# First weights, first decay rows, keys and offsets landed one stage early in a kept SBUF tile

**Profiler page.** How to read it: one execution, slowest core, us unless ns; L and a number is a source line. 1 busy time by engine, 2 the same in 40 slices (tenths; PEclk the granted TensorE clock), 3 DMA queues, 4 the chain that set the end, 5 groups by cost and what they waited for, 6 DMA issues and landing times. The chain is left out here.

```text
span 1624.0 us, 25312 instructions; the slowest of 8 cores (1610.4 to 1624.0 us)
## 1 busy us (share of the span) xinstructions
PE 1404.2 (86%) x9740; PEld 1288.9 (79%) x9740; DVE 1068.7 (66%) x1939; ACT 887.5 (55%) x1498; POOL 190.3 (12%) x256
## 2 busy tenths in 40 slices
PE   2569999999879999971499999999999689699997
PEld 1269999999878888860499989989989588588885
DVE  2627777777744988885367766767756555776664
ACT  4415565555536889984266666666666335622222
POOL 0000000000000000000334333334233100000000
PEclk9879999999979999995599998999989799799999
DMA  8333444444242222201531004014010184077672
GB/s 257 117 109 107 159 159 159 159 160 148 83 155 78 72 83 91 81 17 24 177 101 55 13 14 137 12 29 121 17 48 1 49 301 156 31 236 259 241 250 112
DMA packets 70760, 185.96 MB, mean 115 GB/s; under 512 B 12576, under 2 KB 35760, under 8 KB 67440
## 3 DMA queue, kind: packets, MB, share of 16 engines
q1 hardware_dynamic: 59744, 158.00, 30.3%
q10 hardware_dynamic: 10896, 26.33, 4.5%
HBM read 162.72 MB, written 21.58 MB: 113 GB/s over the span
## 5 line engine op out<-in xcount | busy, mean ns | idle before, releaser
L456 PE MATMUL p_ps_d<-u_hi,p_w_hi 128*128 128x396 f32 (+3 forms) x672 | 209.4, 312 | 32.5 <-DVE p_w_lo L323 32.5
L456 PE MATMUL p_ps_d<-u_hi,p_w_lo 128*128 128x396 f32 (+3 forms) x672 | 207.6, 309 | 0.0
L456 PE MATMUL p_ps_d<-u_lo,p_w_hi 128*128 128x396 f32 (+3 forms) x672 | 206.8, 308 | 0.0
L1731 DVE TENSOR_TENSOR d_xs<-d_ps_x,d_level 128x512 fp32r<-128x512 f32 (+1 forms) x192 | 118.3, 650 | 78.9 <-PE d_ps_x L1573 78.6
L1904 ACT ACTIVATE d_tt<-d_ps_x 128x512 fp32r<-128x512 f32 (+1 forms) x192 | 110.3, 574 | 88.0 <-PE d_ps_x L1585 87.4
L456 PEld LDWEIGHTS p_ps_d<-u_hi,p_w_hi 128*128 128x128 f32 x672 | 127.3, 189 | 32.9 <-DVE p_w_lo L323 32.5
L999 PE MATMUL l_ps_d<-u_hi,l_w_hi 128*128 128x256 f32 (+3 forms) x448 | 141.3, 315 | 11.9 <-DVE l_w_lo L323 11.9
L999 PE MATMUL l_ps_d<-u_hi,l_w_lo 128*128 128x256 f32 (+3 forms) x448 | 135.4, 302 | 0.0
L999 PE MATMUL l_ps_d<-u_lo,l_w_hi 128*128 128x256 f32 (+3 forms) x448 | 134.9, 301 | 0.0
L1585 PE MATMUL d_ps_x<-d_xs,d_ut 128*128 128x256 f32 x720 | 124.0, 293 | 9.7 <-DVE d_xs L1731 9.7
L456 PEld LDWEIGHTS p_ps_d<-u_hi,p_w_lo 128*128 128x128 f32 x672 | 127.6, 190 | 0.2
(11 more groups left out here) (314 smaller groups left out, 3430.3 us busy)
## 6 DMA issues: line engine op xcount, KB each, us to landing
m_raw<-in_w_up SPq DMA_DIRECT2D x43, 512.0 KB, 5.8
p_raw<-in_w_in SPq DMA_DIRECT2D x32, 512.0 KB, 4.5
p_ada_w<-in_w_ada SPq DMA_DIRECT2D x16, 1024.0 KB, 5.9
l_raw<-in_w_in SPq DMA_DIRECT2D x32, 512.0 KB, 3.9
merge_raw<-in_w_up SPq DMA_DIRECT2D x21, 512.0 KB, 5.9
m_raw<-in_w_down SPq DMA_DIRECT2D x20, 512.0 KB, 3.7
a_ada_w<-in_w_ada SPq DMA_DIRECT2D x8, 1024.0 KB, 15.9
d_rbt<-decay_scratch SPq DMA_DIRECT2D x60, 128.0 KB, 4.2
```

Source lines behind the costliest of these rows:

```text
L456: mm = e.matmul(ps_d[no % 3][:, 0:width], wt[:, slot, k, :], u[:, k, c0:c0 + width], start=(i == 0), stop=(i == 3 * KT - 1))
L1731: e.tensor_tensor(by_two(xs[place_of(rnd, half)], n), by_two(of4(ps_x[place_of(rnd, half)]), n), spread(level_mask[:, s:s + n // 2, l, :]) ...
```

**Old kernel.**

| | us |
|---|---|
| median of three runs | 1626.32 (1624.51 to 1630.09) |
| profiled execution, its own time | 1625.84 |
| its span, slowest core | 1624.0 (the others 1610.4 to 1621.5) |
| TensorE matmul busy | 1404.2 (86%) |
| VectorE, ScalarE busy | 1068.7 (66%), 887.5 (55%) |
| first DMA issued in `project` | 89.05 |
| first DMAs issued in `rg_lru` | 455.79 |
| first DMA issued in `deltanet` | 764.28 |
| TensorE's wait for its first weights in `project` | 32.5 |
| TensorE's wait for its first weights in `rg_lru` | 11.9 |
| TensorE's waits at the start of `deltanet`: first keys, first masked factor | 32.5, 21.6 |

**Task.**

```python
u = modulate(rmsnorm(h, g_pre_mix[l]), m_c[0], m_c[1], m_x[0], m_x[1], n_ctx)
q, k, v, z, a, b, xl, yl, mg = jnp.split(u @ w_in[l], split_at, axis=-1)
y_dn = gated_deltanet(q, k, v, z, a, b, dn_conv[l], dn_a_log[l], dn_dt_bias[l], dn_onorm[l], n_ctx)
y_lru = rg_lru(xl, yl, lru_conv[l], lru_conv_b[l], lru_w_rg[l], lru_b_rg[l], lru_w_ig[l], lru_b_ig[l], lru_lambda[l], n_ctx)
g_dn, g_lru = jnp.split(jax.nn.sigmoid(mg + b_merge[l]), 2, axis=-1)
mix = (g_dn * (y_dn @ w_branch_dn[l]) + g_lru * (y_lru @ w_branch_lru[l])) @ w_out[l]
h = h + gate_rows(rmsnorm(mix, g_post_mix[l]), m_c[2], m_x[2], n_cur)
...
f = jax.nn.gelu(f_gate) * f_val   # ConvFFN
```

**Change tried.** A tile `w_raw` of three weight blocks is kept in SBUF for the whole kernel; it replaces the rings of raw weights of `project` and `rg_lru` and the tile that the merge's first weights land in. At the end of its DMA program, `norm_and_modulate` loads the first three blocks of `project` into it and waits for them; `project` does so for `rg_lru`, and `rg_lru` loads the first decay rows, the keys of the context and two offset masks of the delta stage. `rg_lru` splits its first weight ahead of its small lambda computation. In `deltanet` the other first loads are issued in another order, most of them by SyncE in place of ScalarE, and the mask sums on VectorE move from before the first `window` into `first_u`. Two tiles of the first stage share their memory with two others, and its `halo` load waits for the first sum.

```diff
@@ -173,8 +173,8 @@
...
         rs = sb("a_rs", [P, UN])
-        ut = sb("a_ut", [P, 2, UN])
-        halo = sb("a_halo", [P, UN])
+        ut = sq
+        halo = acc
         ps_ss = ctx.enter_context(nc.psum_tensor("a_ps_ss", [P, 4, 512], F32))
@@ -195,8 +195,10 @@
...
                 ada.load(e, i, io["w_ada"][i])
+            e.wait_ge(sum_mm, 1)
             e.dma_start(halo[:], io["halo"]).then_inc(halo_in, 16)
             e.dma_start(sh.core[:], io["core"]).then_inc(core_in, 16)
+            land_next(e, sh, (io["w_ab"], io["w_in"][BLK_K], io["w_in"][BLK_Q]), sem("a_next_in"))
             e.wait_ge(core_in, 16)
@@ -310,7 +312,7 @@
...
     slot, raw = n % w.slots, n % w.raw_slots
-    e.wait_ge(w.loaded[raw], 16 * (n // w.raw_slots) + 16)
+    wait(e, w.loaded[raw], 16 * (n // w.raw_slots + 1 - w.landed))
@@ -329,10 +331,10 @@
...
-    def __init__(self, nc, sh, ctx, tag, slots, raw_slots, raw=None):
+    def __init__(self, nc, sh, ctx, tag, slots, raw_slots, raw=None, landed=0):
         sb = lambda n, of, d: ctx.enter_context(nc.sbuf_tensor(f"{tag}_{n}", [P, of, KT, P], d))
         sems = lambda n, of: [sh.sem(f"{tag}_w_{n}{i}") for i in range(of)]
-        self.slots, self.raw_slots = slots, raw_slots
+        self.slots, self.raw_slots, self.landed = slots, raw_slots, landed
         self.hi, self.lo = sb("w_hi", slots, F32R), sb("w_lo", slots, F32R)
@@ -341,10 +343,24 @@
...
         raw, before = n % self.raw_slots, n - self.raw_slots
+        if before < 0 and self.landed:
+            return
         if before >= 0:
...
+    def all_split(self, e, jobs):
+
+        for n in range(jobs - self.raw_slots, jobs):
+            e.wait_ge(self.lo_ok[n % self.slots], n // self.slots + 1)
+
+
+def land_next(e, sh, blocks, landed):
+
+    for i, block in enumerate(blocks):
+        e.dma_start(sh.raw[:, i], block).then_inc(landed, 16)
+    e.wait_ge(landed, 16 * len(blocks))
+
@@ -352,7 +368,7 @@
...
         sem = sh.sem
-        w = WeightSlots(nc, sh, ctx, "p", 4, 3)
+        w = WeightSlots(nc, sh, ctx, "p", 4, 3, (sh.raw, [sem(f"p_loaded{i}") for i in range(3)]), landed=1)
         AHEAD = w.slots - 1
@@ -439,6 +455,8 @@
...
                     e.dma_start(ada_w[:], io["w_ada"][ADA_FIRST + i]).then_inc(ada_in, 16)
+            w.all_split(e, len(JOBS))
+            land_next(e, sh, [io["w_in"][b] for b in (BLK_XL, BLK_YL, BLK_MG)], sem("p_next_in"))
@@ -917,7 +935,7 @@
...
         sem = sh.sem
-        w = WeightSlots(nc, sh, ctx, "l", 4, 3)
+        w = WeightSlots(nc, sh, ctx, "l", 4, 3, (sh.raw, [sem(f"l_loaded{i}") for i in range(3)]), landed=1)
         W = OWN0 + OWN
@@ -978,6 +996,17 @@
...
+            w.all_split(e, len(JOBS))
+            first_in = sem("l_first_in")
+            for half in range(2):
+                for d in range(2):
+                    row = d * HEADS + half
+                    e.dma_start(sh.first_rows[half][:, 2 * d:2 * d + 2].rearrange("p c n -> p (c n)"),
+                                sh.grow_d[row:row + 1, 0:2 * P].broadcast_to([P, 2 * P])).then_inc(first_in, 16)
+            e.dma_start(sh.first_keys, sh.k_d[0:2].rearrange("h p n -> p h n")[:, :, 0:N_CTX]).then_inc(first_in, 16)
+            e.dma_start(sh.first_off, io["off"][:, 2:4]).then_inc(first_in, 16)
+            e.wait_ge(first_in, 16 * 6)
+
         @block.gpsimd
@@ -1022,6 +1051,7 @@
...
         def _(e):
+            low_weight(e, w, 0)
@@ -1097,7 +1127,6 @@
...
             e.memset(mask[:], 0.0).then_inc(mask_ok, 1)
-            low_weight(e, w, 0)
             for m in range(TURNS):
@@ -1119,6 +1148,7 @@
...
         def _(e):
+            high_weight(e, w, 0, mm_ok, 0)
             e.wait_ge(lam_v, 1)
@@ -1185,7 +1215,6 @@
...
-            high(0)
             for m in range(TURNS):
@@ -1366,8 +1395,7 @@
...
-        off_in, masks_in, first_keys, first_off, first_masks = (
-            sem(f"d_{x}") for x in ("off_in", "masks_in", "first_keys", "first_off", "first_masks"))
+        off_in, masks_in, first_masks = (sem(f"d_{x}") for x in ("off_in", "masks_in", "first_masks"))
         keys_in = [sem(f"d_keys_in{i}") for i in range(2)]
@@ -1408,7 +1436,7 @@
...
         def rows_loaded(rnd, half):
-            return 16 * sum(len(rows_of(r, h)) for r in range(rnd + 1) for h in range(2)
+            return 16 * sum(len(rows_of(r, h)) for r in range(1, rnd + 1) for h in range(2)
                             if place_of(r, h) == place_of(rnd, half) and (r < rnd or h >= half))
@@ -1428,19 +1456,23 @@
...
                 two = lambda x: x[2 * p:2 * p + 2].rearrange("h p n -> p h n")
-                at = 0 if p else N_CTX
-                e.dma_start(kt[:, p % 2, :, at:], two(sh.k_d)[:, :, at:]).then_inc(keys_in[p % 2], 16)
+                e.dma_start(kt[:, p % 2], two(sh.k_d)).then_inc(keys_in[p % 2], 16)
+                if p == 0:
+                    for lo, hi in ((0, 4), (4, 9)):
+                        e.dma_start(off[:, lo:hi], io["off"][:, lo:hi]).then_inc(off_in, 16)
+                    e.dma_start(level_mask[:, 2:], io["level"][:, 2:]).then_inc(masks_in, 16)
+                    load_rows(e, 1, 1)
+                    load_rows(e, 1, 0)
+                    e.dma_start(strict[:], io["strict"]).then_inc(masks_in, 16)
                 for dst, src in ((qt[:, p % 2], sh.q_d), (zs[:, p % 2], sh.z_d), (krow[:, p % 2].rearrange("p h c n -> p h (c n)"), sh.krow_d),
...
-            e.dma_start(kt[:, 0, :, 0:N_CTX], sh.k_d[0:2].rearrange("h p n -> p h n")[:, :, 0:N_CTX]).then_inc(first_keys, 16)
-            load_rows(e, 0, 1)
-            load_rows(e, 0, 0)
             load_pair(0)
...
                 for half in (1, 0):
-                    load_rows(e, rnd, half)
+                    if rnd > 1:
+                        load_rows(e, rnd, half)
@@ -1464,7 +1496,9 @@
...
-                e.wait_ge(rb_in[place_of(rnd, half)], rows_loaded(rnd, half))
+                if rnd:
+                    e.wait_ge(rb_in[place_of(rnd, half)], rows_loaded(rnd, half))
+                rows = rbt[place_of(rnd, half)] if rnd else sh.first_rows[half]
@@ -1475,7 +1509,7 @@
...
                     of = sh.gcol[:, c:c + 2, g:g + 1] if got[x + 1][2] != c else sh.gcol[:, c, g:g + 2].unsqueeze(2)
-                    y = e.tensor_tensor(dec[place_of(rnd, half)][:, x:x + 2], rbt[place_of(rnd, half)][:, x:x + 2], of.broadcast_to([P, 2, P]), ALU.subtract)
+                    y = e.tensor_tensor(dec[place_of(rnd, half)][:, x:x + 2], rows[:, x:x + 2], of.broadcast_to([P, 2, P]), ALU.subtract)
                 y.then_inc(diff_ok[half], 1)
@@ -1535,14 +1569,12 @@
...
             def keys_by_keys(rnd, half):
-                if rnd == 0:
-                    e.wait_ge(first_keys, 16)
-                else:
+                if rnd:
                     e.wait_ge(keys_in[parity(rnd)], 16 * (pair(rnd) // 2 + 1))
...
                 for x, (hd, c) in enumerate(products(rnd, half)[0]):
-                    kc = key_of(rnd, hd, c)
+                    kc = key_of(rnd, hd, c) if rnd else sh.first_keys[:, hd, c * P:c * P + P]
                     mm = e.matmul(q(ps_x[place_of(rnd, half)], x), kc, kc, start=True, stop=True)
@@ -1688,14 +1720,13 @@
...
-                if rnd == 0:
-                    e.wait_ge(first_off, 16)
                 if rnd == 1:
...
                 mask = 0 if own(rnd) else 2 + mask_set(rnd, half)
+                bound = off[:, mask:mask + n // 2] if rnd else sh.first_off
                 e.wait_ge(diff_ok[half], rnd + 1)
-                e.tensor_tensor(by_two(dec[place_of(rnd, half)], n), by_two(dec[place_of(rnd, half)], n), spread(off[:, mask:mask + n // 2]),
+                e.tensor_tensor(by_two(dec[place_of(rnd, half)], n), by_two(dec[place_of(rnd, half)], n), spread(bound),
                                 ALU.min).then_inc(dd_ok[half], 1)
@@ -1710,14 +1741,24 @@
...
+            def first_masks_turned():
+
+                e.wait_ge(first_masks, 16)
+                e.tensor_tensor(base[:], level_mask[:, 0], level_mask[:, 1], ALU.add).then_inc(base_ok, 1)
+                e.wait_ge(base_ok, 1)
+                e.tensor_tensor(base[:], base[:], sh.ident.unsqueeze(1).broadcast_to([P, LEVELS, P]), ALU.subtract).then_inc(base_ok, 1)
+                e.wait_ge(base_ok, 2)
+                turn_masks(e, 0, 2, turned)
+                e.wait_ge(turned, 2)
+
             def first_u(rnd, half):
...
                 s = mask_set(rnd, half)
-                e.wait_ge(unit_ok[half], rnd + 1)
-                if rnd == 0:
-                    e.wait_ge(turned, 2)
+                if (rnd, half) == (0, 1):
+                    first_masks_turned()
                 if rnd == 1:
                     e.wait_ge(turned_rest, 2)
+                e.wait_ge(unit_ok[half], rnd + 1)
@@ -1875,12 +1916,6 @@
...
                 exponents(0, half)
-            e.wait_ge(first_masks, 16)
-            e.tensor_tensor(base[:], level_mask[:, 0], level_mask[:, 1], ALU.add).then_inc(base_ok, 1)
```

(17 more changed lines are left out.)

**Outcome.** Run time went down by 1.1%.

| | before | after |
|---|---|---|
| median, us | 1625.63 (1624.51 to 1630.09, 4 runs) | 1606.42 (1605.43 to 1614.13, 4 runs) |
| ratio, 95% interval | | 0.9887 [0.9851, 0.9923] |
| profiled execution, its own time and span | 1625.84, 1624.0 | 1614.13, 1612.3 |

What follows compares the result with a forecast made beforehand. The prediction took TensorE standing still at three stage starts as the time to save: 5.0 us in `project`, 5.0 in `rg_lru` and 12 to 14 in `deltanet`, together 22 to 24 us, giving 1603 us, range 1597 to 1610.

Steps and rivals of the forecast that it cites:

- three starts of stages at which TensorE stood still: Starts of `project`, `rg_lru` and `deltanet`: TensorE waits there, and starting earlier saves 22 to 24 us in sum.
- `project`, forecast 5.0 us less: Start of `project`: with the first block in place, TensorE starts at about 91.5 us instead of 96.45.
- `rg_lru`, forecast 5.0 us less: Start of `rg_lru`: first split no longer behind the lambda chain, so TensorE starts at 458.2 us instead of 463.25.
- the lambda chain, now about 2 us later: In `rg_lru`: the chain comes about 2 us later, behind the first split, and nothing needs it at once.
- `deltanet`, forecast 12 to 14 us less: Start of `deltanet`: rows, keys and offsets already there, so TensorE starts at 778 to 780 us instead of 792.33.
- the first masks were taken at the 9.4 us to landing: Start of `deltanet`: first masks, issued at about 764.7 us, take 9.4 us to landing, so 774.
- the 4 to 6 forecast: In `deltanet`: masks to first factor product takes 4 to 6 us, was 6.2, as two steps are done ahead.
- The loads moved into the stages before: Loads moved to earlier stages fall where DMA queues are nearly idle and end before those stages do; no size given.
- the way to a slower kernel: `deltanet` second-round loads in one queue land some 20 us late, first masks too; near 1632 us; chance of slower 0.03.
- The sum, forecast 22 to 24 us: Whole kernel: the savings at the three stage starts add to 22 to 24 us, giving 1603 us.
- each start passes through to the end whole: After the starts: TensorE stays busy almost without a break in `project`, so its 5.0 us stays; all savings summed whole.

**Why the prediction was right, and where it was off.**

The measured time fell from 1625.63 to 1606.42 us; the forecast was 1603, within 1597 to 1610, from three starts of stages at which TensorE stood still. The main cause of the gain is the one that it named: data for the next stage is in SBUF when the stage begins. The largest part is the delta stage: from its first work to its first factor product it took 24.8 us before and 11.3 after, in the mean of eight cores. With its first rows, keys and offsets loaded inside the stage again it took 22.2 us, and with them landed early but its other loads and its mask sums in their old places 13.5.

- `project`, forecast 5.0 us less: the first dense product came at 95.4 us and comes at 90.7, 4.6 less. With those blocks loaded inside the stage again it came at 95.8. Right, and the cause is the landing alone. The 5.0 us were read from core 0, whose first block was among the slowest: the eight cores waited 3.8 to 5.1 us for it.
- `rg_lru`, forecast 5.0 us less: 7.5 us from the stage's first work to the first product became 2.4. Right. Both parts of the change are needed: with the weights landed but the lambda chain first it was 7.5 us, with the split first but the weights late 6.4. The profile before showed only the chain as what VectorE and ScalarE waited for; the DMA ended only about 1 us ahead of it, at 3.3 to 4.7 us from issue when the block is loaded there again, and the chain at 5.1.
- The step that missed here: the lambda chain, now about 2 us later, was said to be needed by nothing at once. The stage from its first product to its end grew from 300.5 to 301.3 us, and with the chain first again it was 300.5. The early landing for the delta stage may have a share in it as well: without it the length was 300.8. With both in place it was 301.2 to 301.4 in four other variants. How the 0.9 us divides stays open, as the cores scatter by as much.
- `deltanet`, forecast 12 to 14 us less: 13.5 in the mean. That the number fits is in part luck, as two terms of this step were off and offset each other. The start before was read from core 0, the longest of the eight: four cores took 26.3 to 27.8 us and four 22.0 to 23.1. And the first masks were taken at the 9.4 us to landing of the same core; in the mean of the cores it was 7.9 us before and 7.2 after (5.5 to 8.3). From the masks to the product it was 3.9 to 5.3 us, at the lower end of the 4 to 6 forecast. So the product came 10.6 to 11.9 us into the stage, where the forecast had 13.5 to 15.5; core 0 gained 17.1 us, and the four quick cores 10.1 to 12.4. The Trainium skill says, in "DMA: Bandwidth & Descriptors", Queues, rings and completion order, that the semaphore increment of a transfer lands only after every earlier write of the same DMA engine, across its queues. By that rule the masks' completion has to follow the writes queued ahead of it. The traces lean that way (7.9 and 8.1 us in the mean of the cores in the two kernels with rows and first keys in the same stage, 7.1 to 7.3 in three without), but after the change the masks landed later on three of the cores, and no run here separates the rule from a plain lack of bandwidth.
- The loads moved into the stages before were said to fall where the DMA queues are nearly idle, and to end before those stages do. The first half held for the delta stage's loads alone: on core 2 of the kernel before, the DMA engines were busy for 0.07 of the time from 690 to 700 us, but for 0.51 from 50 to 60 us and 0.36 from 415 to 435, where the blocks for `project` and `rg_lru` are loaded now. These blocks took 9 to 11 us to landing there. The second half was right: they were in place over 20 us before they were needed, and neither the first stage nor `project` grew by anything that shows.
- The moved mask sums were counted inside those 12 to 14 us. With them before the windows again the distance was 13.3 us, so they are worth 1.9 (from the masks to the product 6.4 us on every core, with them moved 3.9 to 5.3). The new order of the other loads showed no gain, and no loss either: the way to a slower kernel, a second round that waits for its rows, did not come, as the stage from the factor product on went from 502.0 to 502.9 us.
- The sum, forecast 22 to 24 us and measured 19.2: the starts give 4.6 + 5.1 + 13.5 = 23.2 us in the mean of the cores, so none of them is missing. The step that was too large is that each start passes through to the end whole. Some 2 us went in the stretches behind them (0.9 in `rg_lru`, 0.8 after the factor product, 0.3 from the merge on): the mean span of the profiled execution fell by 21.2 us, from 1616.6 to 1595.4, once the 4.4 us of a lower clock on two cores are taken off. The three later executions had a mean core of 1596.8 to 1600.2 us, 1598.4 together, and a slowest one 5 to 7 us above it, as before (7.4). The kernel before had mean cores of 1616.5, 1617.5 and 1618.4 us in three other executions in which every core kept a mean clock of 0.927 or more, so by these executions the mean fell by some 19 us, as the time did. Where the rest of the 23.2 us lies is open, as they have a span and a clock for each core but no trace. Stretches of one kernel differ by more than that from core to core: in one variant the delta stage from the factor product on took 498.8 us on one core, with a granted clock of 0.94 from 760 to 1000 us, and 511.6 on another, with 0.88.

On the landing itself: the Trainium skill ("DMA: Bandwidth & Descriptors", Anatomy of one DMA) puts a DMA at about 2.0 us fixed plus its bytes at 436 GB/s, a fit for DMAs issued by GpSimd. For a block of 512 KB that gives an estimate of 3.2 us; the traces here show 3.3 to 5.1 us for the first block of a stage, issued by SyncE, by core. The measured numbers decide.

**What to carry to other kernels.**

Where a stage begins with a load, look at what ends last after the load is gone: here it was a chain of small operations in `rg_lru`, where each part alone was worth a fifth of the gain or nothing, and the next transfer, the masks, in `deltanet`. A small chain that nobody needs at once may go behind the first split, but it may not be free: the stage behind it grew by 0.9 us, of which the chain's share isn't shown. Price a start on all cores, not on the slowest one alone: its wait may be the longest of the eight, as the 27.8 us were against a mean of 24.8.

**What the runs showed of the hardware.**

- Two cores, 0 and 1, ran at a granted clock of 0.81 (the mean of a stretch; its two levels are 1.2 and 2.4 GHz) from 130 to 220 us of one execution while their TensorE was busy in all of that time; the six others had 1.00 in the same stretch, as busy and on the same work. The stage took 17.5 us longer on those two.
- The same transfer of 448 KB at the same place landed in 5.5 to 10.1 us depending on the core and the kernel: before the change cores 0 and 2 had 9.4 and 10.1 us and cores 1 and 3 had 5.8 and 5.7; after it cores 0 and 2 had 6.1 and 5.5, and cores 1 and 3 had 8.3 and 8.1. What sets the cores apart was not tried.
- `ACT_TABLE_LOAD` took 1.28 us, twice in the lambda chain; the Trainium skill ("ScalarE: Activation LUTs", What ACT_TABLE_LOAD costs) gives 1283 ns for the load, and the trace agrees. For the whole switch the same section gives about 2.66 us, with a drain of the engine; in the chain before the change the `ACTIVATE` behind a load started 1.29 us after the load did, and the load 0.01 us after the `ACTIVATE` ahead of it had ended, so the measured price of the switch there is 1.3 us.
